# Modulations inside the latent attention, its queries and keys turned tile by tile, and the last mix turned inside its products

## The diff under test

1. `mod5` to `mod8` move, by halves, into the latent attention: PE runs one half after steps 9, 12, ... 30 (`ATT_MODS`), all in bank 3; DVE and ACT follow a step later. `mod9` stands ahead of the head loop, `mod10` behind head 1. The planner's orders move with them: the load of `mod5.0` waits for `mq.0`, of `mod5.1` for `mq.1`, the following halves for each other, `mk` for `mod8`.
2. The splits of `mq.0` and `mq.1` move from ahead of the attention to its steps 5 and 8, on ACT and on DVE.
3. The up-projections go by tiles in the order 2, 3, 0, 1: query products, key products, keys turned, queries turned (`LATENTS`). `uq1` becomes a load on POOL's queue into `presplit`; POOL rotates keys ahead of queries.
4. Turns without a gain (`plain`: h in the gate, both halves of `cat` where no gain stands) skip `presplit`: ACT casts from the bank, DVE subtracts from the bank and frees it.
5. `forget_sums` issues 10 wider products for 20 narrow ones.
6. `mq`, `mk` and `mv` turn through six banks.
7. In the head loop, the products with z and the splits of `z00` and `mo` are placed so that tiles end with heads; `ve_times_z(0)` moves ahead of the second weights.
8. In the first mix, the four casts of the second half move ahead of the split of `out00.0` on ACT.
9. In GLA both `nq` halves stand ahead of `BT`, in banks (3, 6) and (4, 5).
10. The last mix (`te_last_cat`) turns its first half inside `z11` and its second inside `out10`; the residual is added by DVE in place of POOL, and ACT squares in halves.

```diff
+ATT_MODS = {9 + 3 * j: (5 + j // 2, j % 2) for j in range(8)}
...
-    one("uq1", "w_uq", 0, 3, 512, 768)
     one("ukv", "w_ukv", 0, 2, 0, 1024)
     fm("mq", "l0_w_in", eo[3], eo[4])
-    mods(5, 1)
+    mods(5, 4)
     fm("mk", "l0_w_in", eo[4], eo[5])
-    mods(6, 1)
     tm("mv", "l0_w_in", eo[5], eo[6])
-    mods(7, 1)
     tm("z00", "l0_w_in", eo[8], eo[8] + 512)
-    mods(8, 2)
+    mods(9, 1)
...
-    ahead = {5: "mq.1", 6: "mk.1", 7: "mv.1", 8: "z00.0", 9: "z00.0", 10: "mo.0", 11: "z01.1"}
+    ahead = {5: "mq.0", 6: "mq.0", 7: "mq.0", 8: "mq.0", 9: "z00.0", 10: "mo.0", 11: "z01.1"}
...
-        self.mod_ring, self.up_ring = Ring(2, 7, 7, 7, 3, 6, 3, 6, 6, 6, 6, 3), Ring(4, 5, 6)
+        self.mod_ring, self.up_ring = Ring(2, 7, 7, 7, 3, 3, 3, 3, 3, 6, 6, 3), Ring(4, 5, 6)
...
+        if plain:
+            u.plain = K.plains
+            K.plains += 1
+        elif pair:
...
+    for what, i in LATENTS:
+        if what == "q":
+            for c, n in enumerate((512, 256)):
+                w = K.uq1 if c else K.raw("uq0")
+                u = te_bank(K, K.gemm.next(), (f"uq{c}", i))
+                t.wait_ge(*K.taken_out(("cq", i, 0)))
+                t.wait_ge(K.sem("uq1_in"), 16) if c else t.wait_ge(K.slot_in[SLOT["uq0"]], K.slot_value["uq0"])
+                m = te_products(K, u.ps[:, 0:n], [(K.cqT[:, k, i * P:(i + 1) * P], w[:, k, 0:n]) for k in range(3)]).then_inc(K.full[u.b], 1)
+                if c == 0:
+                    K.freed["uq0"] = K.full[u.b], u.full
+        elif what == "k":
+            w = K.raw("ukv")
+            for hh in range(2):
+                u = te_bank(K, K.gemm.next(), ("ukv", i, hh))
+                t.wait_ge(*K.taken_out(("ckv", i, 0)))
+                t.wait_ge(K.slot_in[SLOT["ukv"]], K.slot_value["ukv"])
+                te_products(K, u.ps, [(K.ckvT[:, k, i * P:(i + 1) * P], w[:, k, hh * 512:hh * 512 + 512]) for k in range(2)]).then_inc(K.full[u.b], 1)
+                K.freed["ukv"] = K.full[u.b], u.full
+        elif what == "q turned":
+            ready = [K.taken_out(("uq1", i))] if i < 2 else [(K.sem("q_rotated"), i - 1)]
+            K.note["q_turned", i] = te_heads_turn(K, ("q", i), K.q_tm, ready)
+        else:
+            K.note["k_turned", i] = te_heads_turn(K, ("k", i), K.k_tm, [(K.sem("k_whole"), TILE_AT[i] + 1)])
 
     te_attention(K, "M", {"M": Operands(
         lambda h, qt: K.qT[0:QK, h, qt * P:(qt + 1) * P], lambda h, w: K.kT[0:QK, h, 0:w], lambda h, j: K.v_tm[:, j, pair_of(h)],
-        lambda: [K.taken_out(("k", 3, 0)), K.taken_out(("k", 3, 1))], lambda: [], Ring(0, 1, 2), 0)})
+        lambda: [K.taken_out((x, i, c)) for x, i in (("k", 1), ("q", 1)) for c in range(2)], lambda: [], Ring(0, 1, 2), 0)},
+        during={n: lambda m=m, k=k: te_mods(K, m, (k,)) for n, (m, k) in ATT_MODS.items()})
...
+TILES = (2, 3, 0, 1)
+TILE_AT = {i: n for n, i in enumerate(TILES)}
+TILE_BEFORE = dict(zip(TILES[1:], TILES))
+LATENTS = [(what, i) for i in TILES for what in ("q", "k", "k turned", "q turned")]
...
+        for d, tri, whole in ((0, "tri_u", ((1, 4, 0, 3), (2, 4, 0, 2), (3, 4, 0, 1))),
+                              (1, "tri_l", ((0, 1, 1, 2), (2, 4, 0, 2), (2, 3, 1, 2), (3, 4, 0, 1), (2, 3, 3, 4)))):
+            t.matmul(gbp[:, :, d, :], K.sqc(tri), K.glog[:, :, d, :], start=True, stop=False)
+            for o0, o1, s0, s1 in whole:
+                m = t.matmul(gbp[:, o0:o1, d, :], K.sqc("ones"), K.glog[:, s0:s1, d, :], start=False, stop=(o0, s0) == whole[-1][0::2])
...
+    wide = Ring(0, 1, 2, 7, 4, 5)
+    te_fm(K, "mq", range(4), all_u, 0, 512, forget_sums, wide)
...
-    te_fill(side, 12)
-    te_mods(K, 8)
+    te_fill(side, 14)
+    te_mods(K, 9)
     for h in range(ML_H):
         last = h + 1 == ML_H
         if not last:
@@ -976,22 +992,31 @@
                 te_fill(side, 1)
         if not last:
             te_mlstm_scores(K, h + 1)
-            if h != 1:
-                te_mods(K, 9 + h // 2)
-            te_fill(side, 14)
+            if h == 1:
+                te_mods(K, 10)
+
+            te_fill(side, 14 if h else 16)
...
+def te_last_cat(K):
+
+
+    tiles = (2, 3)
+    te_tm(K, "z10", tiles, lambda i: [])
+    z = te_tm_steps(K, "z11", tiles, lambda i: [])
+    te_fill(z, 8)
     for i in tiles:
-        for c in range(2):
-            te_turn(K, ("cat", layer, i, c), (K.g_out, K.na_out)[c][:, i - tile0, :], 512, [gated(K, layer, c, i)])
-    for c in range(2):
-        te_tm(K, f"out{layer}{c}", [i - tile0 for i in tiles], lambda i: [K.turned(("cat", layer, i + tile0, 1, 0))])
+        te_turn(K, ("cat", 1, i, 0), K.g_out[:, i - 2, :], 512, [gated(K, 1, 0, i)])
+        te_fill(z, 4)
+    operands = lambda n, w, kk, k: (512, [x[:, kk, n * P:(n + 1) * P] for x in K.uT], [x[:, k, 0:512] for x in w])
+    turned = lambda c: lambda n: [K.turned(("cat", 1, n + 2, c, 0))]
+    out = [te_project_steps(K, f"out1{c}", range(2), turned(0), operands, 2, late=turned(1)) for c in range(2)]
+    te_fill(out[0], 8)
+    for i in tiles:
+        te_turn(K, ("cat", 1, i, 1), K.na_out[:, i - 2, :], 512, [gated(K, 1, 1, i)], plain=True)
+    te_fill(out[0], 8)
+    te_fill(out[1], 16)
...
-    nq = [te_fm_steps(K, "nq", range(4), c, none, S, S) for c in (0, 2)]
+    nq = [te_fm_steps(K, "nq", range(4), c, none, S, S, Ring(*banks)) for c, banks in ((0, (3, 6)), (2, (4, 5)))]
     nk = [te_fm_steps(K, "nk", range(4), c, none, 0, 512, Ring(4, 5)) for c in (0, 2)]
-    te_fill(nq[0], 16)
+    for steps in nq:
+        te_fill(steps, 16)
...
+    during = {5 + 3 * j: (lambda p=p: ac_split(K, p)) for j, p in enumerate(first)}
+    during.update({n + 1: (lambda m=m, k=k: ac_after(K, f"mod{m}.{k}")) for n, (m, k) in ATT_MODS.items()})
+    ac_attention(K, "M", during=during)
...
+        ac_side(K, (1, 4, 6)[h])
         ac_mlstm_weights(K, h + 1, 1)
-        if h != 1:
-            ac_mods(K, 9 + h // 2)
-        ac_side(K, 2 * h + 2)
-    ac_side(K, 7)
+        if h == 1:
+            ac_mods(K, 10)
+        for n in ((2, 3), (5,), (7,))[h]:
+            ac_side(K, n)
...
-    ac_after(K, "out00.0")
     for i in range(4):
         ac_hi(K, ("cat", 0, i, 1, 0), [x[:, 4:8, :] for x in K.uT], i * P, 4, 0, [K.note["z_done", 0]] if i == 0 else ())
+    ac_after(K, "out00.0")
...
+def ve_plain(K, groups, dst, nb=4):
+
+    v = K.v
+    for key, tok, j0 in groups:
+        u = K.uses[key]
+        hi, lo = (x[:, j0:j0 + nb, tok:tok + P] for x in dst)
+        v.wait_ge(K.sem("plain_hi"), u.plain + 1)
+        v.tensor_tensor(lo, u.ps[:, 0:nb * P].rearrange("p (j q) -> p j q", j=nb), hi.bitcast(F32), ALU.subtract).then_inc(K.empty[u.b], 1)
...
+    during = {5 + 3 * j: (lambda p=p: ve_split(K, p)) for j, p in enumerate(SPLITS_AFTER["ukv"])}
+    during.update({n + 1: (lambda m=m, k=k: ve_mods(K, m, (k,))) for n, (m, k) in ATT_MODS.items()})
+    ve_attention(K, "M", {"M": Result(lambda qt: K.a_tm[:, qt, :], False, None, 0, None)}, during=during)
...
+    ve_times_z(K, 0)
     ve_mlstm_weights(K, 0, 1)
-    ve_times_z(K, 0)
-    ve_mods(K, 8)
+    ve_mods(K, 9)
...
+def ve_last_mixed(K, c, n):
+
+    v, x_ = K.v, half(K.H[:, 2 + n, :], c)
+    v.wait_ge(*K.taken_out((f"out1{c}", n)))
+    v.tensor_tensor(x_, x_, K.probsT[:, 2 * c + n, :], ALU.add).then_inc(K.sem("last_mixed"), 1)
...
+    g.wait_ge(*K.turned(("um0", 3, 1)))
+    g.dma_start(K.uq1, K.ins["w_uq"][:, 512:768].rearrange("(k p) n -> p k n", p=P)).then_inc(K.sem("uq1_in"), 16)
```

More of the change, by code:

```diff
@@ L201, in _landings @@
             late = late[1:]
-        while name not in ("uq0", "uq1") and done < len(due) and due[done] in slot:
+        while name != "uq0" and done < len(due) and due[done] in slot:
             put(slot[due[done]], due[done])
@@ L258, in __init__ @@
     def __init__(self, b, ps, before, full, empty):
-        self.b, self.ps, self.before, self.full, self.empty, self.n = b, ps, before, full, empty, None
+        self.b, self.ps, self.before, self.full, self.empty, self.n, self.plain = b, ps, before, full, empty, None, None
 def bc(ap, n):
@@ L465, in turned @@
     def turned(self, key):
+        if self.uses[key].plain is not None:
+            return self.taken_out(key)
         return self.sem("turned_lo"), self.uses[key].n + 1
@@ L581, in te_fm_steps, with te_turn @@
                             ring=ring)
-def te_turn(K, key, src, width, ready, pair=True, diag=None):
+def te_turn(K, key, src, width, ready, pair=True, diag=None, plain=False):
     t = K.t
@@ L945, in te_mlstm @@
         m.then_inc(K.full[u.b], 1)
-    te_fm(K, "mk", range(4), all_u, 0, 512, lambda: te_mods(K, 6))
-    mv = te_tm_steps(K, "mv", range(4), all_u)
+    te_fm(K, "mk", range(4), all_u, 0, 512, ring=wide)
+    mv = te_tm_steps(K, "mv", range(4), all_u, wide)
     te_fill(mv, 16)
-    te_mods(K, 7)
-    u = te_bank(K, K.turn.next(), ("mrow",))
+    u = te_bank(K, 3, ("mrow",))
     mtp = u.ps[:, 0:32].rearrange("p (t d h) -> p t d h", t=4, d=2)
@@ L1176, in ac_hi @@
     a, u = K.a, K.uses[key]
```

(21 more changed lines are left out.)

238 lines of the change are left out of this document (96 added, 142 removed).

## What the kernel has to compute

```python
for layer in range(2):
    shift_l, scale_l, gate_l = split(silu(c) @ w_mod + b_mod, 3)     # and the same for c_ctx
    u_lat = rmsnorm_2(h_lat, norm) * (1 + scale_l) + shift_l         # and u_ctx
    y_lat, y_ctx = mixer(u_lat, u_ctx, ...)
    h_lat = h_lat + gate_l * y_lat                                   # h_ctx in layer 0 alone
return rmsnorm_2(h_lat, final_norm)

# layer 0
cq, ckv, k_rope, mq, mk, mv, mo, gates, z = split(u @ w_in)
q = rmsnorm_2(cq) @ w_uq        # rank 384, 8 heads of 64 + 32 rotated
k, v = rmsnorm_2(ckv) @ w_ukv   # rank 256; q and k_rope of latents get a 2-d rotation
a = attention(q, k, v)          # latents see context and latents, the context itself
h = mlstm(silu(conv(mq, mk)), mv, gates)    # 4 heads, both directions
y = (concat(a, head_rmsnorm(sigmoid(mo) * h)) * silu(z)) @ w_out
# layer 1
y = (concat(head_rmsnorm(gla(gq, gk, gv, ga)), neighbourhood(nq, nk, nv)) * silu(z)) @ w_out
```

## Baseline

| | |
|---|---|
| time, median of 3 runs | 1143.58 us (1143.01 to 1145.66) |
| the profiled execution | 1144.73 us, span 1143.4 us |
| mean granted TensorE clock | 0.946 |
| busy PE / DVE / ACT / POOL | 1002.8 / 554.7 / 416.7 / 207.7 us |
| moved by DMA | 134.11 MB, mean 117 GB/s |

### Profiler output for the unedited kernel

How to read it: one execution, slowest core, us unless ns; L and a number is a source line. 1 busy time by engine, 2 the same in 40 slices (tenths; PEclk the granted TensorE clock), 3 DMA queues, 4 the chain that set the end, 5 groups by cost and what they waited for, 6 DMA issues and landing times.

```text
span 1143.4 us, 15064 instructions
## 1 busy us (share of the span) xinstructions
PE 1002.8 (88%) x6174; PEld 822.0 (72%) x6174; DVE 554.7 (49%) x850; ACT 416.7 (36%) x690; POOL 207.7 (18%) x292
## 2 busy tenths in 40 slices
PE   5899869999998889769998988798898979898976
PEld 5786759899987679438786746577677858675865
DVE  3756454444446642045437444536445334655553
ACT  4344444443445643235411222321325255213442
POOL 2500122101012324200011001003224002730002
PEclk9999989999999899898988989899899989999989
DMA  9733136676665223221043334223323322132040
GB/s 308 234 112 110 38 101 223 224 239 215 210 218 191 79 70 116 74 74 37 1 130 104 119 109 149 73 75 111 111 75 114 92 74 74 38 111 74 1 148 37
DMA packets 83801, 134.11 MB, mean 117 GB/s; under 512 B 4858, under 2 KB 42668, under 8 KB 83477
## 3 DMA queue, kind: packets, MB, share of 16 engines
q1 hardware_dynamic: 79520, 120.54, 31.9%
q0 software_dynamic: 3456, 9.13, 2.4%
q10 hardware_dynamic: 756, 3.48, 0.9%
HBM read 132.04 MB, written 1.10 MB: 116 GB/s over the span
## 4 chain that ended last, share of the span: by engine, by line
PE 69%; DVE 10%; ACT 8%; issue 6%; POOL 6%; DMA 2%; ACTq 0%; POOLq 0%; SPq 0%; DVEq 0%
PE banks L516 24%; PE banks L681 8%; PE banks L778 8%; PE banks L799 8%; PE banks L668 4%; PE banks L559 4%; PE banks L649 3%; ACT w_hi L1147 3%; DVE w_lo L1627 3%; PE banks L656 3%; PE banks L594 2%; PE banks L621 1%; DVE uT_lo L1640 1%; POOL arena L2492 1%; DVE arena L2069 1%
## 5 line engine op out<-in xcount | busy, mean ns | idle before, releaser
L1627 DVE TENSOR_TENSOR w_lo<-wraw,w_hi 128x2048 fp32r<-128x2048 f32 (+3 forms) x83 | 194.9, 2351 | 233.9 <-ACT w_hi L1147 233.9
L1147 ACT CAST w_hi<-wraw 128x2048 fp32r<-128x2048 f32 (+3 forms) x83 | 154.6, 1863 | 205.0 <-PE banks L516 101.4
L516 PE MATMUL banks<-w_hi,uT_hi 128*128 128x512 f32 (+2 forms) x400 | 159.1, 398 | 15.1 <-DVE uT_lo L1640 10.1
L516 PE MATMUL banks<-w_hi,uT_lo 128*128 128x512 f32 (+2 forms) x400 | 154.8, 387 | 0.0
L516 PE MATMUL banks<-w_lo,uT_hi 128*128 128x512 f32 (+2 forms) x400 | 154.7, 387 | 0.0
L516 PE MATMUL banks<-uT_hi,w_hi 128*128 128x256 f32 (+1 forms) x264 | 94.7, 359 | 18.0 <-DVE arena L2223 7.0
L516 PEld LDWEIGHTS banks<-w_hi,uT_hi 128*128 128x128 f32 x400 | 77.7, 194 | 30.7 <-issue 9.8
L516 PE MATMUL banks<-uT_lo,w_hi 128*128 128x256 f32 (+1 forms) x264 | 90.4, 343 | 0.0
L516 PE MATMUL banks<-uT_hi,w_lo 128*128 128x256 f32 (+1 forms) x264 | 90.1, 341 | 0.0
L516 PEld LDWEIGHTS banks<-w_hi,uT_lo 128*128 128x128 f32 x400 | 77.2, 193 | 14.4
L516 PEld LDWEIGHTS banks<-w_lo,uT_hi 128*128 128x128 f32 x400 | 77.9, 195 | 13.0
(11 more groups left out here) (264 smaller groups left out, 1863.3 us busy)
## 6 DMA issues: line engine op xcount, KB each, us to landing
wraw<-in_l_w_in SPq DMA_DIRECT2D x26, 1024.0 KB, 5.1
wraw<-in_l_w_mod SPq DMA_DIRECT2D x17, 1024.0 KB, 5.2
wraw<-in_w_up SPq DMA_DIRECT2D x16, 1024.0 KB, 5.4
wraw<-in_w_down SPq DMA_DIRECT2D x14, 1024.0 KB, 5.1
wraw<-in_l_w_out SPq DMA_DIRECT2D x8, 1024.0 KB, 5.1
H<-in_l_w_mod SPq DMA_DIRECT2D x7, 1024.0 KB, 7.7
wraw<-in_w_in SPq DMA_DIRECT2D x6, 1024.0 KB, 8.9
wraw<-in_w_ple_gate SPq DMA_DIRECT2D x4, 1024.0 KB, 6.2
```

Source lines behind the costliest of these rows:

```text
L516: m = t.matmul(u.ps[:, 0:n], l[x], r[y], start=(kc + k + j == 0), stop=(kc == kparts - 1 and k == kn - 1 and j == 2))
L1147: a.copy(K.halves(name)[0], K.raw(name)).then_inc(K.sem("weights_hi"), 1)
L1627: v.tensor_tensor(lo, K.raw(name), hi.bitcast(F32), ALU.subtract).then_inc(K.sem("weights_lo"), 1)
```

## Expected

The prediction took PE to bound the kernel (69% of the chain): its work, waits and lower clock. Its terms summed to -35.2: 1109.5 us on the profiled execution, 1108.4 on the median, range 1095 to 1128.

## On the chip

Change in run time: -3.3%.

The changed kernel takes 1106.71 us (median of 4 runs, 1104.4 to 1109.91) against 1144.62 for the kernel before (now of 4 runs): a ratio of 0.9673, 95% interval 0.9644 to 0.9703. The forecast was 1108.4. Its profiled execution, at 1109.91, is the longest of the four, with a span of 1108.6, 34.8 less than before's.

What follows compares the result with a forecast made beforehand.

Steps and rivals of the forecast that it cites:

- the attention's clock: Latent attention: 2.5 us added for the lower clock after pauses at the splits and landings, within 0 and 5.
- GLA: GLA stage: nq's products fill a 7.0 wait, but a wait follows ahead of the chunk products; -2 us (0 to -4.5).
- up-projections: Up-projection stage: key work between query products and their turn covers POOL's rotation; -9.9 us (-8.5 to -10.5).
- latent attention: Attention stage: four modulations added, front wait gone, splits inside stall PE 9.2; +10.6 us (-1 to +16).
- mLSTM, first half: mLSTM's first half: modulations 5 to 7 leave, forget sums halve, DVE's chain sets the end; -11.4 us (-8 to -13).
- head loop: mLSTM head loop: modulation 8 leaves, waits for second weights and w_lo shrink; -9.4 us (-4 to -15).
- first mix: First mix: four casts moved ahead remove the uT_lo wait, plain turns save 0.6; -5.0 us (-2 to -7).
- last mix: Last mix and tail: turns inside z11 and out10 remove waits, the end shortens by 0.9; -8.1 us (-5 to -10).
- "about 70" of empty time: Stages the change touches: their length beyond PE's busy time, put at about 70 us.
- that rival: Head loop, mLSTM, last mix: the next late thing replaces each removed wait; 1123 us, chance 0.22.
- The clock rival: Latent attention: repeated pauses and modulations keep PE at 1.2 GHz; 1150 us, chance 0.08.

Runs made afterwards that it cites:

- q_then_k: The changed kernel with all up-projection queries (product, turn) ahead of all keys, tiles still 2, 3, 0, 1; 1120.28 us, ratio 0.979.
- late_split: The changed kernel with the splits of mq.0 and mq.1 behind attention steps 16 and 18, modulation halves behind 20, 22, ... 34; 1102.62 us.
- late_and_mid: The changed kernel with the later splits and halves of `late_split` and nq's second half behind BT; 1094.76 us, ratio 0.957.
- split_front: The changed kernel with the splits of mq.0 and mq.1 ahead of the attention again, modulations still inside; 1108.02 us, ratio 0.9677.
- sums40: The changed kernel with the forget sums again in 40 narrow products; 1113.15 us, ratio 0.9728.
- times_z_back: The changed kernel with the first product with z behind the second weights again on DVE; 1112.61 us, ratio 0.974.
- gla_old: The changed kernel with the whole GLA edit undone: nq's first half in the shared ring ahead of BT, its second behind; 1108.21 us, ratio 0.969.
- gla_mid: The changed kernel with nq's second half behind BT again, its first half still ahead in its own banks; 1100.77 us, ratio 0.9614.
- mods_back: The changed kernel with modulations 5 to 10 in their old places and the splits of mq.0 and mq.1 ahead of the attention; 1110.07 us, ratio 0.9698.
- staggered casts: `late_and_mid` with ACT's casts behind steps 15 and 17, DVE's subtractions behind 17 and 19; 1094.85 us, ratio 0.956.

## Review

### Why the prediction was right

Its total was right, and most of its steps were; two terms were off, the attention's clock and GLA, GLA even in sign by the profiles. By the profiled executions:

| term | forecast | measured |
|---|---|---|
| up-projections | -9.9 | -9.4 |
| latent attention | +10.6 | +7.6 |
| mLSTM, first half | -11.4 | -13.0 |
| head loop | -9.4 | -12.2 |
| first mix | -5.0 | -3.4 |
| GLA | -2.0 | +3.1 |
| attention N, not in the sum | 0 | +1.9 |
| last mix | -8.1 | -9.3 |

The sum, -35.2 against -34.8, is closer than its terms, and that is luck: what attention, mLSTM, head loop and last mix gave beyond the forecast (8.6) GLA, N and the first mix took back (8.6). The "about 70" of empty time in the prediction's first part is 60.3 by its own numbers; no term uses it.

*Up-projections:* as forecast, first scores at 497.1; `q_then_k` shows that the order does it.

*Attention:* the chain stands in the trace nearly to the number. Counted from the scores of step 5 at 501.0, the first subtraction ends at 6.0 (forecast 6.4), the second at 12.7 (13.7), the step-12 half starts at 18.0 (18.9). The mis-sized term is the 2.5 for the clock, which was added to a chain that already set the time: the half-speed stretch (508 to 515.8) lies inside that chain of splits and landings. The stall with its clock is 70.7 - 54.2 - 7.8 = 8.7, forecast 11.7. A later pair agrees: `late_split` ran this stage at a clock of 0.97, `late_and_mid` at 1.00, and both took 67.41, in this order:

```profile
497.62:565.03 67.41, 64.38 (x608) 50.54 (x609) 34.20 (x75) 31.31 (x83) 5.98 (x12) 0.97 0.43 141
496.24:563.65 67.41, 62.94 (x608) 49.53 (x609) 34.20 (x75) 31.29 (x83) 5.98 (x12) 1.00 0.44 142
```

And there is one wait for a split, not two, as the first landing covers the second split. `split_front` shows what part 2 of the change was worth: nothing measurable.

*mLSTM:* DVE's chain held, with mv.1 waiting 4.4 (forecast about 5). The wider sums gave more than their 3.1: `sums40` takes 6.4 longer, 3.3 of it in the products themselves, and its stage runs at a lower clock.

*Head loop:* the first wait fell to 1.4 as forecast, and `times_z_back` gives that line alone 5.9, where I had 3.3 and a part of 2. The 3.7 for w_lo is gone altogether, where 1.6 was left in the forecast; no run tests that alone. The L2111 waits stayed (6.7 on L2145). PE's waits of over 0.5 in the loop sum to 14.0, where they were 21.0, so the stalls did not move, and that rival falls.

*First mix:* -3.4 in this execution; in the twelve others the stage has 118.1 to 119.2, which is -5 to -6, as forecast. Here the wait ahead of the third turn was 5.5, in the others 3.8 to 5.2. No run undoes this part, so the share of the casts' order and of the plain turns is not shown.

*GLA* is the step that failed: "a wait follows ahead of the chunk products" came true, but with 6.7 it is as long as the 7.0 that was filled, and I let PE's early products save 2 without asking what they now delayed. They delayed `BT`, and the chunk products fell into the lower clock. That the edit as a whole then comes out near zero (`gla_old`), and `gla_mid` at -6, is shown. By these profiles the +3.1 is not the edit's: the same stage had 125.2 in the profile before and 128.3 in `gla_old`, with the same waits of 7.0 and 0.7. There PE worked for 10.0 at half speed between the gates and 909, before for 3.2 in the same part; half of the difference is 3.4 (an estimate).

*Last mix:* the waits of 4.5 and 0.9 became one of 1.1, the half-speed stretch ahead of `out` is gone, and the end comes 7.5 after PE's, before 9.2, a gain of 1.7 where 0.9 was forecast. The stage has 54.7 or 54.8 in all thirteen versions that hold the edit; no run undoes it, so which of its parts gave what is read from the traces alone.

*Attention N:* its half-speed stretch was longer (6.8 against 3.4) and the next product waited 0.7. Over the versions the stage varies from 36.2 to 38.1 with no edit in it.

*The clock rival* didn't happen: the clock fell for 6.8 behind the wait of 3.2, was back at 1.00 by 515.8 and stayed there behind the wait of 0.6 at 519. By the Trainium skill, "TensorE: Matmul & The Clock Gate", section "A second HAM failure mode: psum-queue depth-cycling", short pauses between groups of matmuls in a loop over banks made the clock swing in another kernel. Here the attention ran its last 47.77 at 1.00 with six modulation halves in between, but PE was busy for all of it: the pauses that the rule tells of were not there, so this trace doesn't test it. Nor did the trace of before, with PE busy for 48.58 of 49.30, speak against it, as I had it.

### What to carry to other kernels

PE does most of the work in every stage, and moving its work from stage to stage bought little (`mods_back`: 2 to 3 of 38 us, not clear of the spread); look for the waits, and price an order by what ends last behind it. Work put into another engine's wait is free only until something else in that queue is ready: nq's first half filled the wait, its second half delayed what everybody waited for. When a split or a load is moved, follow the whole chain behind it (cast, subtraction, slot, landing, use); removing its first link, as the staggered casts did, only showed the next.

### What the runs showed of the hardware

TensorE's clock fell while the engine was busy without a gap. Ahead of the head loop PE runs eight products of operands with 2 rows, then four with 4 rows. In the changed kernel they start at 644.49, and the clock falls from 1.00 to 0.50 at 648.7:

```profile
644.49:648.71 4.22, 4.22 (x11) 1.89 (x11) 3.25 (x5) 1.90 (x1) 0.00 (x0) 1.00 0.00 0
648.71:655.54 6.83, 6.83 (x10) 2.74 (x9) 4.95 (x6) 2.34 (x7) 0.00 (x0) 0.50 0.06 5
```

In all fourteen profiles it falls there, 2.4 to 5.4 after the first of these products, with no gap of PE ahead of the fall. Behind the four products on 2 rows at the start of layer 1 it falls in ten of the fourteen, 2.2 to 3.1 after the first. So not only waits precede a fall. That the few rows are the cause is not shown, for no run changed these products.

The eight gate products of layer 1, whose operands have 33 rows, show what that costs and how it differs between executions. In the changed kernel they ran at a mean clock of 0.68, in 5.24 of work without a gap, behind a gap of 0.8 that stands in all fourteen profiles:

```profile
895.96:901.20 5.24, 5.24 (x9) 1.73 (x9) 2.29 (x1) 2.92 (x4) 0.00 (x0) 0.68 0.28 73
```

The same eight took 3.67 at 1.00 in the kernel before, and 4.36 in `gla_mid`, where an earlier stretch at half speed begins near 888. How much of the spread between executions of one kernel comes from that was not measured.
